# PEER's first products as 256-column products, with waits of TensorE for its own products

**Profiler page.** The page is one execution under the profiler, slowest core; times in us unless marked ns, Lnnn a source line. Parts: engine busy times, 40 slices in busy tenths (PEclk is TensorE's granted clock), DMA queues, the critical chain, the costliest instruction groups (busy, mean ns, idle before and its releaser), DMA issues. The chain is left out here.

```text
span 2073.3 us, 37782 instructions
## 1 busy us (share of the span) xinstructions
PE 2032.4 (98%) x13979; PEld 1885.0 (91%) x13979; DVE 1600.3 (77%) x2980; ACT 1254.9 (61%) x2707; POOL 1100.5 (53%) x604
## 2 busy tenths in 40 slices
PE   9899999999999999999999999999999999999999
PEld 8789998888999999877998888899999988997888
DVE  7667986677699889666698677768998978467676
ACT  6555577777566665655446777766666655555443
POOL 2207987777677774011697777767777525000000
PEclk9999999999999999999999999999999999999999
DMA  5145665555799999554565555678999966335554
GB/s 173 52 154 169 203 192 183 184 183 183 261 350 366 355 329 332 157 163 127 164 202 178 184 183 184 185 247 314 374 350 353 352 205 191 110 122 173 187 190 153
DMA packets 151095, 451.78 MB, mean 218 GB/s; under 512 B 20720, under 2 KB 25584, under 8 KB 150912
## 3 DMA queue, kind: packets, MB, share of 16 engines
q1 hardware_dynamic: 127936, 381.64, 55.8%
q0 software_dynamic: 22688, 67.72, 8.7%
q10 hardware_dynamic: 288, 0.01, 0.0%
HBM read 439.14 MB, written 9.44 MB: 216 GB/s over the span
## 5 line engine op out<-in xcount | busy, mean ns | idle before, releaser
L250 ACT ACTIVATE hi<-raw 128x1024 fp32r<-128x1024 f32 (+2 forms) x705 | 740.0, 1051 | 486.3 <-DMA raw<-in_peer_v 107.5
L259 POOL TENSOR_TENSOR lo<-raw,hi 128x1024 fp32r<-128x1024 f32 x256 | 619.2, 2430 | 196.5 <-ACT hi L250 194.6
L259 DVE TENSOR_TENSOR lo<-raw,hi 128x1024 fp32r<-128x1024 f32 (+2 forms) x449 | 543.6, 1214 | 187.2 <-ACT hi L250 186.4
L1535 PE MATMUL bank<-pe_middle,hi 128*128 128x384 f32 x2048 | 411.3, 341 | 2.3 <-DVE pe_middle L1864 1.1
L1535 PEld LDWEIGHTS bank<-pe_middle,hi 128*128 128x128 f32 x2048 | 348.5, 189 | 4.2 <-DVE pe_middle L1864 2.1
L1489 PE MATMUL bank<-xx,hi 128*128 128x512 f32 x1176 | 302.6, 396 | 0.0
L1500 PEld LDWEIGHTS bank<-xx,lo 128*128 128x128 f32 x2048 | 269.6, 188 | 13.5
L1500 PE MATMUL bank<-xx,lo 128*128 128x256 f32 x2048 | 280.7, 280 | 0.0
L1540 PE MATMUL bank<-pe_middle,lo 128*128 128x192 f32 x2048 | 266.9, 271 | 0.0
L1540 PEld LDWEIGHTS bank<-pe_middle,lo 128*128 128x128 f32 x2048 | 265.5, 191 | 0.0
L1489 PEld LDWEIGHTS bank<-xx,hi 128*128 128x128 f32 x1176 | 218.1, 189 | 41.2
(11 more groups left out here) (431 smaller groups left out, 3422.0 us busy)
## 6 DMA issues: line engine op xcount, KB each, us to landing
raw<-in_peer_u SPq DMA_DIRECT2D x256, 512.0 KB, 3.6
raw<-in_peer_v SPq DMA_DIRECT2D x256, 512.0 KB, 6.1
raw<-in_w_gate_up SPq DMA_DIRECT2D x44, 512.0 KB, 3.9
raw<-in_w_in SPq DMA_DIRECT2D x34, 512.0 KB, 4.4
raw<-in_gla_w_in SPq DMA_DIRECT2D x24, 512.0 KB, 3.8
raw<-in_w_down SPq DMA_DIRECT2D x22, 512.0 KB, 3.5
raw<-in_w_query SPq DMA_DIRECT2D x16, 512.0 KB, 3.5
pe_aside<-pe_stage SPq DMA_DIRECT2D x32, 256.0 KB, 4.4
```

The lines of the kernel that those rows point to most:

```text
L250: act.activation(k.hi[:, n % RING, at_hi:at_hi + x * e], k.raw[:, n % RAW, 0:x * e], ACT.Copy).then_inc(k.hi_done, 1)
L259: eng.tensor_tensor(k.lo[:, n % RING, at_lo:at_lo + x * e], k.raw[:, n % RAW, 0:x * e], k.hi[:, n % RING, at_hi:at_hi + x * e].bitcast(F32 ...
L1535: pe.matmul(k.bank[V_BANK[c]][:, 0:2 * TD], cols, middle[:, v % MID].rearrange("p s t -> p (s t)"), start=(v == 0), stop=False, skip_group ...
```

**Timings so far.**

| what | value |
|---|---|
| profiled execution, device time | 2075.05 us |
| its span in the profile | 2073.3 us |
| TensorE matmul busy | 2032.4 us (98%) |
| VectorE busy | 1600.3 us (77%) |
| ScalarE busy | 1254.9 us (61%) |
| GpSimd busy | 1100.5 us (53%) |
| the fold, L1842, x168 | 115.8 us busy, mean 689 ns |
| wide product, L1489, x1176 | mean 396 ns |
| 256-column product, L1495, x704 | mean 279 ns |
| granted TensorE clock, mean | 0.996 |

**Task.**

```python
def peer_ffn(x, w_query, sub_keys, u_tab, v_tab):
    ...
        s_top, i_top = lax.top_k(s, PEER_TOPK)
        ...
        gate = jax.nn.softmax(best, axis=-1)
        u = u_tab[idx]
        h = jax.nn.gelu(jnp.einsum('bthkd,btd->bthk', u, xi).astype(jnp.float32), approximate=False)
        w = (gate * h).astype(xi.dtype)
        return jnp.einsum('bthk,bthkd->btd', w, v_tab[idx])
```

**Change tried.** All 128 slabs of the first products take the form of slabs 0 to 43, with `hi` at the same offset (`SKEW`). `fold`, its buffer `whole` and its semaphore are gone; Gelu reads the bank. In slab 2 and in the slab behind each pair of sums TensorE signals the end of the slab's last high product and waits for that signal before its low products.

```diff
-            add_slab(k, k.dram["peer_u"][l, i], KD, P, k.lo_pool, (0 if i >= LEAD else SKEW, SKEW))
+            add_slab(k, k.dram["peer_u"][l, i], KD, P, k.lo_pool, (SKEW, SKEW))
...
+STEPS = (2,) + tuple(i + 1 for i in sorted(PAIR_AT))
...
-                    if i >= LEAD:
-                        for c in range(KD - 1):
-                            pe.matmul(k.bank[i % 3][:], hi[:, r, c * P:(c + 1) * P],
-                                      k.xx[:, c].rearrange("p s t -> p (s t)"), start=(c == 0), stop=False,
-                                      skip_group_check=True)
-                    else:
-                        for c in range(KD):
-                            cols = slice(SKEW + c * P, SKEW + (c + 1) * P)
-                            pe.matmul(ps, hi[:, r, cols], k.xh[:, c], start=(c == 0), stop=False)
-                            pe.matmul(ps, hi[:, r, cols], k.xl[:, c], start=False, stop=False)
+                    for c in range(KD):
+                        cols = slice(SKEW + c * P, SKEW + (c + 1) * P)
+                        pe.matmul(ps, hi[:, r, cols], k.xh[:, c], start=(c == 0), stop=False)
+                        last = pe.matmul(ps, hi[:, r, cols], k.xl[:, c], start=False, stop=False)
+                    if i in STEPS:
+
+                        last.then_inc(stepped.sem, 1)
+                        pe.wait_ge(stepped.sem, stepped.at(STEPS.index(i) + 1))
                     pe.wait_ge(*k.lo_at[u0 + i])
                     for c in range(KD):
                         cols = slice(SKEW + c * P, SKEW + (c + 1) * P)
-                        last = pe.matmul(ps, lo[:, r, cols], k.xh[:, c], start=False,
-                                         stop=(c == KD - 1 and i < LEAD), skip_group_check=(i >= LEAD))
-                    if i >= LEAD:
-                        last = pe.matmul(k.bank[i % 3][:], hi[:, r, (KD - 1) * P:KD * P],
-                                         k.xx[:, KD - 1].rearrange("p s t -> p (s t)"), start=False, stop=True,
-                                         skip_group_check=True)
+                        last = pe.matmul(ps, lo[:, r, cols], k.xh[:, c], start=False, stop=(c == KD - 1))
                     last.then_inc(k.eaten, 1)
...
-                    if i >= LEAD:
-                        act.wait_ge(folded.sem, folded.at(i - LEAD + 1))
-                    else:
-                        act.wait_ge(k.eaten, u0 + i + 1)
+                    act.wait_ge(k.eaten, u0 + i + 1)
                     ps, cut = first_ps(i), g * GROUP
-                    made = whole[:, i % 2] if i >= LEAD else ps
...
-                    dve.tensor_reduce(whole[:, i % 2], k.bank[i % 3][:].rearrange("p (s t) -> p t s", s=2), AX_X, ALU.add)\
-                       .then_inc(folded.sem, 1)
...
                 for i in range(LEAD, NK):
-                    fold(i)
                     for g in turn_of(i):
```

More of the change, by code:

```diff
@@ L1325, in peer @@
     names = ("q_act", "q_dve", "zeroed", "keyed", "scored", "s_act", "s_dve", "counted", "raised", "powered",
-             "ranked", "turned", "equal", "hotted", "lowered", "summed", "spread", "applied", "bent", "gated", "m_hi", "m_lo", "folded",
-             "placed", "weighed", "mixed", "added", "merged", "halved", "joined", "returned")
+             "ranked", "turned", "equal", "hotted", "lowered", "summed", "spread", "applied", "bent", "gated", "m_hi", "m_lo",
+             "placed", "weighed", "mixed", "added", "merged", "halved", "joined", "returned", "stepped")
     (q_act, q_dve, zeroed, keyed, scored, s_act, s_dve, counted, raised, powered, ranked, turned, equal, hotted,
-     lowered, summed, spread, applied, bent, gated, m_hi, m_lo, folded, placed, weighed, mixed, added, merged, halved, joined,
-     returned) = (k.sig(f"pg_{x}" if x in BOTH else f"pe_{x}") for x in names)
+     lowered, summed, spread, applied, bent, gated, m_hi, m_lo, placed, weighed, mixed, added, merged, halved, joined,
+     returned, stepped) = (k.sig(f"pg_{x}" if x in BOTH else f"pe_{x}") for x in names)
     written = [k.sig(f"pe_written{x}") for x in range(2)]
@@ L1345, in peer @@
         count = k.sb(ctx, "pe_count", [P, NK], I32)
-        whole = k.sb(ctx, "pe_whole", [P, 2, T])
         stage = k.sb(ctx, "pe_stage", [P, 2, STAGED, TS])
@@ L1661, in bend @@
                         act.wait_ge(written[b % 2].sem, written[b % 2].at(16 * (b // 2)))
-                    last = act.activation(stage_of(i), made[:, TD:T], ACT.Gelu)
+                    last = act.activation(stage_of(i), ps[:, TD:T], ACT.Gelu)
                     if cut:
-                        last = act.activation(ps[:, 0:cut], made[:, 0:cut], ACT.Gelu)
+                        last = act.activation(ps[:, 0:cut], ps[:, 0:cut], ACT.Gelu)
                     if cut < TD:
-                        last = act.activation(hidden[:, i, cut:], made[:, cut:TD], ACT.Gelu)
+                        last = act.activation(hidden[:, i, cut:], ps[:, cut:TD], ACT.Gelu)
                     last.then_inc(bent.sem, 1)
@@ L1949, in peer @@
     gated.advance(NK - LEAD - 1)
-    folded.advance(NK - LEAD)
+    stepped.advance(len(STEPS))
     for x in (equal, hotted, lowered, summed, spread, applied):
@@ L3096, in ffn @@
     bent_up, folded, middle, m_hi, m_lo, stepped, done, stored = (
-        k.sig(f"pe_{x}" if x in ("bent", "folded", "m_hi", "m_lo") else f"ff_{x}") for x in names)
+        k.sig(f"pe_{x}" if x in ("bent", "folded", "m_hi", "m_lo", "stepped") else f"ff_{x}") for x in names)
     order = ffn_order()
```

**Forecast.** TensorE was taken to bound the first-product stage. Gains of about 7 us per layer, 14 us in all, nearly cancel 50 waits costing 15 us (8.5 us at the least), giving 2074.0 us, range 2066 to 2081 us.

**Outcome.** The edit cost 0.60% of the run time.

| | before | after |
|---|---|---|
| median | 2075.11 us (4 runs, 2074.46 to 2076.05) | 2087.36 us (4 runs, 2084.0 to 2089.4) |
| profiled execution: device time, span | 2075.05, 2073.3 us | 2084.0, 2082.3 us |

The kernel is 12 us slower: ratio 1.0060, 95% interval 1.0049 to 1.0072. The profiled execution of the changed kernel is the fastest of its four, so its trace accounts for 9.0 us of the 12.

A forecast was written before the change was run, and what follows sets the result against it.

The forecast's parts named there:

- gain for the slabs without a wait: First products: 60 slabs per layer without a wait go from 2.78 to 2.72 us, gaining 3.6 us per layer.
- The wait of 0.43 us at the head of the second products: TensorE's wait for gated numbers at the start of the second products may shrink, since the fold is gone.
- the price of a slab with a wait: First products: a wait costs 0.3 us (at least 0.17), 50 cost 15 us; 24 slabs behind sums gain 1.3 us.
- Slab 2, the second term that was mis-sized: First products: slabs 2 to 18 start at the fast pace instead of the slow, 17 x 0.11 = 1.9 us per layer.
- The rival that was named: Sums do not upset the pace, or it falls back soon after waits: 2092 us at worst; chance of slower 0.23.

**Why the prediction was wrong.**

The prediction was 2074 us, no change, within 2066 to 2081 us. Measured were 2087.36 us, 12.2 us more than before.

**The main cause.** Behind the pairs of sums the 256-column products are slower than the wide ones, and the waits that were to mend this cost more than they bring back. With the 256-column products alone, without the waits, the kernel took 2080.13 us, 7.1 us more than before on the same chip: TensorE runs them at the slower of their two paces, 2.83 us a slab, where the wide form keeps 2.78 us. With the waits most slabs do run at 2.72 us, but each slab that holds a wait takes 3.22 us. A stretch of 10 slabs with three pairs of sums takes 30.68 us in the wide form, 31.15 us in 256-column products without waits, and 31.35 us with them. Put into the kernel before, where no faster pace appeared behind them, the waits alone brought it to 2092.46 us, 19.4 us more.

**What was right.** TensorE bounded the stage, and the 104 us of work that VectorE lost made neither stretch of slabs shorter. There are two paces for the same products, 2.83 and 2.72 us a slab. A wait mostly brings the fast one back: 48 of the 50 in the trace left the fast pace behind them, and 7 us of gain for the slabs without a wait came in as booked. The wait of 0.43 us at the head of the second products went away.

**The step that failed: the price of a slab with a wait.** The prediction priced a wait at 0.3 us, of which its rows showed 0.17, and booked the slab that holds it as a gain of 0.05 us: 0.25 us a slab in all. The trace has that slab at 3.22 us, against 2.85 us for the same slab of the wide form, 0.37 us more. The gap behind the last high product is 0.34 us where 0.12 is usual; the eight low products behind the wait take 1.03 us and not 0.91, nearly all of that at the first; and the sixteen high products in front of the wait still run at the slow pace, 0.118 us each and not 0.113. With 48 slabs at +0.37 us the loss is 17.8 us, where the prediction had 12, and the 118 fast slabs without a wait give back 7.1 us at 0.06 us each. That is 10.7 us of loss in the slabs from 44 on; in the trace, at equal clock, it is about 10.5 us.

The Trainium skill, "TensorE: Matmul & The Clock Gate", section Back-to-back issue gap, gives for the isolated gap of a product of 256 columns 262 cycles at full clock, by estimate 109 ns; the stream of these traces shows 113 and 118 ns, and the measurement decides. The same page of the Trainium skill, section Single matmul latency, gives (398 + N) / 2.4 ns for a single bf16 product at full clock, by estimate 273 ns for 256 columns; the trace, in which the ends of products are modelled, has 278 to 280 ns for these of f32.

**Slab 2, the second term that was mis-sized.** Booked was 1.9 us of gain a layer, from starting at the fast pace in slab 2, for one wait of 0.3 us. In the first layer the wait there cost 0.32 us, and the slow pace stayed until TensorE waited a moment for a low part in slab 18, as before the change. In the second layer the fast pace held, and 15 slabs gained 1.6 us; but TensorE then came too early for GpSimd's low part in slab 18, waited there, and 0.8 us went back. Slabs 2 to 18 took 0.33 us more than before in the first layer and 0.52 us less in the second: some 0.2 us gained in both together, where 3.2 us were booked. These two terms, 6 and 3 us, make up most of the distance from the 2074 us forecast to the 2084.0 us of the profiled execution.

**The rival that was named** (slower, 2092 us at worst, because sums do not upset the pace or because it falls back soon after each wait) has the right side, by a wrong road: the sums do upset it (only the first pair does not in every trace), and behind a wait that worked the fast pace lasts until the next pair. The slab with the wait is too dear for the two or three slabs that it speeds up, 0.11 us each. The rival's sum was also too low by its own figures: 120 slabs at +0.05 us and 15 us of waits give 2096 us.

**What stays open.** What puts TensorE in either pace was not found. It is not that the sums are float16: with two 256-column products in their place the slabs still ran at 2.83 us, and the 256-column form stayed 5.7 us behind the wide one (2048.17 against 2042.46 us). It is not the new offset of the high parts: at the old one the form without waits took 2084.74 us, 10.5 us above the kernel before, with slabs of 2.86 us. There the fast pace ended with the first slab at the old offset, before any sums, so the sums are not the only thing that ends it. How much of the 12.2 us the waits add to the form is known only roughly: the stretches of 10 slabs give 3 us, the measured times 5 us with overlapping intervals (ratio to before 1.0025 to 1.0054 without, 1.0049 to 1.0072 with the waits). It is not known either what the longer executions of the changed kernel (up to 2089.4 us) add to the profiled one (2084.0 us); more waits that fail to restore the pace, as two of 50 did there, could do it, but those executions have no trace.

**What to carry to other kernels.**

A faster pace seen in one stretch of a trace is not a property of the instruction's form: ask what began it and what ends it, and price the form at the pace it has behind whatever interrupts it in the new place. A wait of TensorE for its own product has to be priced from the start of the last product to the steady stream behind it, here 0.33 to 0.36 us or three products of 256 columns, and it must be followed by enough work at the better pace: at 0.11 us gained a slab over the slow pace, more than three slabs. A faster stretch can also run into the next supplier, as slab 18 did into GpSimd's low part. Where the wait can be put into the old kernel alone, that one run gives its bare price.

**What the runs showed of the hardware that was not expected.**

- The same 256-column products run 0.113 or 0.118 us apart for tens of microseconds on end, at a granted clock of 1.00 in both stretches. A delay of about 0.03 us (low products 0.15 us and not 0.12 us behind the last high one) was enough to go from the slow to the fast pace, at 216 us of the trace before; a wait of 0.34 us in slab 2 was not, in the first layer of the changed kernel and in both layers of the wide form with waits.
- A product of 512 columns takes 0.230 us (seven in 1.61 us), 0.005 us less than two of 256 at the slow pace and 0.004 us more than two at the fast one. So which form is the faster one depends on the pace, and behind the sums the slow one is the rule.
- The offset of the weights in their buffer has an effect of its own: 2.86 us a slab at offset 0 and 2.83 us at offset 16 in the 256-column form without waits. In the wide form it moves time only within the slab: at offset 16 the products of 512 columns stand 0.233 us apart and the low ones 0.113, at offset 0 0.230 and 0.118, and a stretch of 10 slabs took 30.63 and 30.68 us.
